# A transformer layer on eight cores: the opening of the first out-projection is rearranged

**Profiler page.** How to read it: one execution, slowest core, us unless ns; L and a number is a source line. 1 busy time by engine, 2 the same in 40 slices (tenths; PEclk the granted TensorE clock), 3 DMA queues, 4 the chain that set the end, 5 groups by cost and what they waited for, 6 DMA issues and landing times.

```text
span 1338.4 us, 17530 instructions; the slowest of 8 cores (1327.5 to 1338.4 us)
## 1 busy us (share of the span) xinstructions
PE 1306.4 (98%) x6475; PEld 1084.4 (81%) x6475; DVE 769.8 (58%) x1082; ACT 573.0 (43%) x907; POOL 379.2 (28%) x277
## 2 busy tenths in 40 slices
PE   9999999999999789999999999999999999999997
PEld 7888888888888567888877988989888888877886
DVE  5965445545455378797775324324543443189986
ACT  5423333333333143445676323223532121377875
POOL 0655655556654003030114423222122100010000
PEclk9999999999999889999999999999999999999999
DMA  7252344333333699664565213113511113389993
GB/s 222 69 172 98 126 126 134 100 113 121 123 106 116 182 282 290 190 211 142 167 219 155 79 43 116 54 57 95 186 47 48 32 48 95 116 277 332 339 330 115
DMA packets 78868, 196.58 MB, mean 147 GB/s; under 512 B 9536, under 2 KB 14016, under 8 KB 78784
## 3 DMA queue, kind: packets, MB, share of 16 engines
q1 hardware_dynamic: 77344, 190.75, 44.9%
q10 hardware_dynamic: 1440, 4.72, 1.2%
HBM read 168.96 MB, written 26.48 MB: 146 GB/s over the span
## 4 chain that ended last, share of the span: by engine, by line
PE 85%; DVE 6%; DMA 5%; ACT 1%; issue 1%; SPq 1%; POOL 0%; ACTq 0%; DVEq 0%; POOLq 0%
PE bank L1540 23%; PE bank L165 16%; PE bank L166 16%; PE bank L167 16%; PE bank L2929 2%; PE bank L2933 2%; PE bank L2930 2%; DMA w_raw<-s_rows 2%; DVE hT_lo L2605 1%; PE bank L2533 1%; PE bank L2520 1%; DMA ffn_lo_raw<-in_units 1%; DVE w_lo L2605 1%; DMA ffn_s_tile<-g_rows 1%; DMA ffn_x<-in_xT 1%
## 5 line engine op out<-in xcount | busy, mean ns | idle before, releaser
L148 DVE TENSOR_TENSOR w_lo<-w_raw,w_hi 128x1024 fp32r<-128x1024 f32 (+1 forms) x106 | 121.3, 1151 | 132.9 <-ACT w_hi L1478 117.5
L165 PE MATMUL bank<-w_hi,hT_hi 128*128 128x512 f32 x436 | 175.6, 403 | 15.2 <-DVE hT_lo L1147 15.1
L166 PE MATMUL bank<-w_lo,hT_hi 128*128 128x512 f32 x436 | 173.0, 397 | 0.0
L167 PE MATMUL bank<-w_hi,hT_lo 128*128 128x512 f32 x436 | 172.8, 396 | 0.0
L1540 PE MATMUL bank<-hT_hi,w_hi 128*128 128x512 f32 (+2 forms) x448 | 160.3, 358 | 0.0
L1540 PE MATMUL bank<-hT_lo,w_hi 128*128 128x512 f32 (+2 forms) x448 | 158.2, 353 | 0.0
L1540 PE MATMUL bank<-hT_hi,w_lo 128*128 128x512 f32 (+2 forms) x448 | 157.4, 351 | 0.0
L165 PEld LDWEIGHTS bank<-w_hi,hT_hi 128*128 128x128 f32 x436 | 83.9, 192 | 34.5 <-DVE w_lo L148 17.1
L167 PEld LDWEIGHTS bank<-w_hi,hT_lo 128*128 128x128 f32 x436 | 83.8, 192 | 18.3
L166 PEld LDWEIGHTS bank<-w_lo,hT_hi 128*128 128x128 f32 x436 | 83.9, 192 | 16.8
L1540 PEld LDWEIGHTS bank<-hT_hi,w_hi 128*128 128x128 f32 x448 | 84.4, 188 | 14.9 <-issue 4.6
(11 more groups left out here) (411 smaller groups left out, 2970.4 us busy)
## 6 DMA issues: line engine op xcount, KB each, us to landing
w_raw<-in_units SPq DMA_DIRECT2D x138, 512.0 KB, 4.5
acc<-in_units SPq DMA_DIRECT2D x36, 512.0 KB, 18.4
more_raw<-in_units SPq DMA_DIRECT2D x36, 512.0 KB, 18.0
g_rows<-ffn_tiles SPq DMA_DIRECT2D x44, 256.0 KB, 3.2
w_raw<-in_units SPq DMA_DIRECT2D x34, 256.0 KB, 6.6
s_rows<-ffn_s_tile SPq DMA_DIRECT2D x31, 256.0 KB, 2.1
w_raw<-s_rows SPq DMA_DIRECT2D x24, 256.0 KB, 3.7
w_raw<-g_rows SPq DMA_DIRECT2D x22, 256.0 KB, 5.4
```

Source lines behind the costliest of these rows:

```text
L148: dve.tensor_tensor(self.lo[:, ring_slot(u), 0:width], tile, self.hi[:, ring_slot(u), 0:width].bitcast(F32), ALU.subtract).then_inc(self.r ...
L165: pe.matmul(out, s_hi, m_hi, start=start and x == 0, stop=False, skip_group_check=onto)
L166: pe.matmul(out, s_hi, m_lo, start=False, stop=False, skip_group_check=onto)
L167: last = pe.matmul(out, s_lo, m_hi, start=False, stop=stop and x == n - 1, skip_group_check=onto)
```

**Old kernel.**

| | before |
|---|---|
| time, median of 2 runs | 1337.79 us (1337.74 to 1337.84) |
| time of the profiled execution | 1340.22 us |
| its span, slowest core (core 3) | 1338.4 us |
| spans of the other cores | 1327.5 to 1334.9 us |
| PE busy | 1306.4 us (98%) |
| DVE, ACT, POOL busy | 769.8, 573.0, 379.2 us |
| mean granted TensorE clock, core 3 | 0.992 |
| time PE waited for `hT_lo` of line 1147 | 15.1 us in 5 waits, the longest 4.4 us |

**Computes.**

```python
def _swiglu(x, w_in, w_out):
    a, u = jnp.split(x @ w_in, 2, axis=-1)
    return (jax.nn.silu(a) * u) @ w_out
...
h = _layer_norm(ALPHA * h + 0.5 * _swiglu(h, ffn1_w_in[i], ffn1_w_out[i]), ln1_g[i], ln1_b[i])
```

**Patch.**

- The three tiles of `out_raw` are allocated ahead of `y` and `positions`, so that they lie over places of `odd_hi`, which holds the high weight forms of the odd pairs (the last pair is one); the forms get another order there (`ODD_HI_PLACE`). `OUT_RAW_OVER` names the product of the last pair after which each tile may be loaded.
- The loads of steps 4, 5 and 6 stand right behind the stores of the pair before the last, each behind that one product; steps 7 and 8 follow. All five stood behind the last product, the last stores and a wait for them.
- The T3 weight blocks of steps 4 to 10 leave `load_step` and get loads and semaphores of their own, partly behind later steps; their T1 sums on VectorE move two steps back (`T1_AFTER`). A ring place that holds the left block of such a step is given back when its T1 is made.
- The blocks of the first four steps get a semaphore each and stand at other steps.
- The row sums of the last two pairs are made in four tiles (`s_tile`, `s2_last`, `s4_last`, `s1_last`), and the right half of the pair before the last is kept in `right_last`. A reload of it from DRAM goes, with the wait before it, and three stores stand together behind the load of step 12.
- Waits for stores stand at the loads and operations that need them. The first four reloads of the input (`X_AGAIN`) move four steps back.
- Some tiles of the attention stage are allocated in another order (not shown), and the first half of the X12 form takes its places from `ODD_HI_PLACE` (not shown).

```diff
--- before.py
+++ after.py
@@ -338,7 +338,7 @@
         return 1
-    return 1 + (PRODUCT_ORDER[n // K2] not in (P5, P7)) + (RAW_SLOTS <= n < K2)
+    return 1 + (PRODUCT_ORDER[n // K2] not in (P5, P7))
@@ -347,11 +347,12 @@
-T1_BEHIND = 8
+T1_BEHIND, T1_AFTER = 8, 2
 SUM_OPS = []
 for at in range(4, 3 * K2):
     x = at + 1 - K2
-    SUM_OPS += [("T1", at)] * (at < K2) + [("T2", x)] * (0 <= x < K2) + [("T4", at - 2 * K2)] * (at >= 2 * K2) + [("T3", x)] * (0 <= x < K2)
+    SUM_OPS += [("T2", x)] * (0 <= x < K2) + [("T4", at - 2 * K2)] * (at >= 2 * K2) + [("T3", x)] * (0 <= x < K2)
+    SUM_OPS += [("T1", at - T1_AFTER)] * (RAW_SLOTS <= at - T1_AFTER < K2)
     SUM_OPS += [("T1", at - T1_BEHIND)] * (0 <= at - T1_BEHIND < RAW_SLOTS)
@@ -420,6 +421,13 @@
+ODD_HI_PLACE = {P7: 0, P3: 1, P4: 2, P2: 3, P1: 4, P6: 5, P5: 6}
+
+OUT_RAW_OVER = (P5, P5, P2)
+
+
+RIGHT_BLOCK_IN, BLOCKS_IN = 7, 14
+
 ODD_BYTES = FORMS * HALF * F32_BYTES
@@ -449,8 +457,8 @@
         arena = K.arena_place
+        W.out_raw, W.out_raw_ready = sb("out_raw", [P, MORE_OUT, DM]), K.ring_ready[:MORE_OUT]
         y, positions = sb("y", [P, 4, HALF]), sb("positions", [P, ROPE_COLS], I32)
-        W.out_raw, W.out_raw_ready = sb("out_raw", [P, MORE_OUT, DM]), K.ring_ready[:MORE_OUT]
         u_sums, rest = sb("u_sums", [P, 4, HALF]), sb("rest", [P, 2, HALF])
@@ -512,7 +520,7 @@
         def w_form(p, j):
-            return (odd_hi, odd_lo, odd_raw)[0][:, j, :] if p % 2 else even_hi[:, j, :], odd_lo[:, j, :] if p % 2 else even_lo[:, j, :]
+            return odd_hi[:, ODD_HI_PLACE[j], :] if p % 2 else even_hi[:, j, :], odd_lo[:, j, :] if p % 2 else even_lo[:, j, :]
...
@@ -554,8 +562,11 @@
-        s_made, gated_in, s4_out, t_in, added = x_sum, x_in[1], x_in[0], x_in[2:4], x_diff
-        S_MADE, GATED_IN, S4_OUT, T_IN, ADDED = 6, 16, 32, 16, 3
+        s_made, gated_in, s4_out, added = x_sum, x_in[1], x_in[0], x_diff
+        S_MADE, GATED_IN, S4_OUT, ADDED = 6, 16, 32, 3
+
+        right_last = first_sum[0]
+        s2_last, s4_last, s1_last = first_sum[1], silu_left, p5_sum[1]
         left_in = [[K.ring_ready[2 * p + row] for row in range(2)] for p in range(EARLY_PAIRS)]
@@ -650,7 +661,7 @@
             def store_right(p):
-                sp.dma_start(K.g_rows[p, :, right], g_right).then_inc(right_stored, 16)
+                sp.dma_start(K.g_rows[p, :, right], right_last if p == LAST_PAIR - 1 else g_right).then_inc(right_stored, 16)
@@ -688,6 +699,11 @@
+            def store_last_sums():
+                for n, (kind, src, done) in enumerate(((P6, s2_last, gated_out), (P3, s4_last, s4_out), (P5, s1_last, gated_out))):
+                    sp.wait_ge(s_made, s_count(K2 - 1, n + 2))
+                    store_s(kind, K2 - 1, src, done)
+
             def store_sums(p):
@@ -702,6 +718,8 @@
                         sp.wait_ge(tok_ready, X_SPLITS + m + 1)
+                        if RAW_SLOTS <= m < K2:
+                            sp.wait_ge(t_made, SUM_AT["T1", m])
                 if what == "fill":
@@ -712,18 +730,24 @@
                 elif n == K2:
+                    sp.wait_ge(gated_out, 48 * (K2 - 1))
+                elif n == 2 * K2 - 1:
                     sp.wait_ge(gated_out, 48 * K2)
+                elif n == 2 * K2:
+                    sp.wait_ge(left_stored, 16 * FT)
+                elif n == 4 * K2:
                     sp.wait_ge(s4_out, S4_OUT + 16 * K2)
+                elif n == 6 * K2:
+                    sp.wait_ge(right_stored, 16 * FT)
                 W.load_step(sp, at, right, rows_of(n))
-                if RAW_SLOTS <= n < K2:
-                    sp.dma_start(weight_sum("T3", n), W.dram[out_unit(n), :, right]).then_inc(W.raw_place(FIRST_UNIT + at)[1], 16)
+
+            def load_right_block(x):
+                sp.dma_start(weight_sum("T3", x), W.dram[out_unit(x), :, right]).then_inc(K.ring_ready[RIGHT_BLOCK_IN + x - RAW_SLOTS], 16)
             def load_blocks(x):
-                if x >= 2:
-                    sp.wait_ge(t_in[x % 2], T_IN + 32 * (x // 2))
                 for kind, cols in (("T1", left), ("T3", right)):
-                    sp.dma_start(weight_sum(kind, x), W.dram[out_unit(x), :, cols]).then_inc(t_in[x % 2], 16)
+                    sp.dma_start(weight_sum(kind, x), W.dram[out_unit(x), :, cols]).then_inc(K.ring_ready[BLOCKS_IN + x], 16)
@@ -782,23 +806,35 @@
             store_sums(LAST_PAIR - 1)
-            store(LAST_PAIR)
-
-            made(sp, LAST_PAIR, P4)
-            sp.wait_ge(right_stored, 16 * FT)
-            sp.wait_ge(left_stored, 16 * FT)
+
             for at in range(RAW_SLOTS, RAW_RING):
+                made(sp, LAST_PAIR, OUT_RAW_OVER[at - RAW_SLOTS])
                 load_step(at)
-            store_s2_s4(K2 - 1)
             for at in range(RAW_RING, RAW_RING + 2):
                 load_step(at)
-            store_s1(K2 - 1)
-            for at in range(RAW_RING + 2, len(STEPS)):
+            store(LAST_PAIR)
+            made(sp, LAST_PAIR, P4)
+            load_right_block(4)
+            for at in range(RAW_RING + 2, RAW_RING + 4):
+                load_right_block(at - 4)
                 load_step(at)
+            load_right_block(7)
+            load_blocks(0)
+            for at in range(K2, len(STEPS)):
+                load_step(at)
+                if at < K2 + 3:
+                    load_blocks(at - K2 + 1)
+                if at == K2:
+                    load_right_block(8)
+                    load_right_block(9)
+                if at == K2 + 1:
+                    store_last_sums()
+                    sp.wait_ge(left_stored, 16 * FT)
+                    sp.wait_ge(right_stored, 16 * FT)
+                    load_right_block(10)
                 if at == SIDE_LOADS:
+                    sp.wait_ge(gated_out, 48 * K2)
                     side.loads(sp)
-                if 0 <= at - RAW_RING - 2 < RAW_SLOTS:
-                    load_blocks(at - RAW_RING - 2)
                 if 0 <= at - T4_OUT < K2:
@@ -955,6 +991,8 @@
                 if at == COPY_AT:
+                    act.wait_ge(s4_out, S4_OUT + 16 * K2)
+                    act.wait_ge(left_stored, 16 * FT)
                     for t in range(4):
@@ -1007,15 +1045,17 @@
                 pool.wait_ge(p7_kept, kept(p))
-                pool.wait_ge(right_stored, 16 * p)
-                pool.wait_ge(s_made, s_count(p // 2, p % 2))
+                last = p == LAST_PAIR
+                pool.wait_ge(right_stored, 16 * (p - last))
+                pool.wait_ge(s_made, s_count(p // 2, p % 2 - last))
                 pool.tensor_tensor(g_right, p5_sum[p % 2], p7_sum, ALU.add).then_inc(right_step, 1)
                 pool.wait_ge(right_step, p57_made(p))
                 pool.wait_ge(combined, u_made(p))
                 pool.tensor_tensor(g_right, g_right, u_sum, ALU.add).then_inc(right_step, 1)
                 pool.wait_ge(right_step, c22_made(p))
                 pool.wait_ge(right_silu, p + 1)
-                pool.tensor_tensor(g_right, g_right, silu_right, ALU.mult).then_inc(right_step, 1)
+                gated = right_last if p == LAST_PAIR - 1 else g_right
+                pool.tensor_tensor(gated, g_right, silu_right, ALU.mult).then_inc(right_step, 1)
@@ -1126,7 +1166,17 @@
                 dve.wait_ge(gated_out, 48 * x)
-                dve.tensor_tensor(s_tile, g_left, g_right, ALU.subtract).then_inc(s_made, 1)
+                dve.tensor_tensor(s_tile, g_left, right_last if x == K2 - 1 else g_right, ALU.subtract).then_inc(s_made, 1)
+
+            def last_sums():
+                x = K2 - 1
+                dve.wait_ge(right_step, g_right_made(LAST_PAIR))
+                dve.wait_ge(s_made, s_count(x, 1))
+                dve.tensor_tensor(s2_last, g_right, s_tile, ALU.subtract).then_inc(s_made, 1)
+                dve.wait_ge(g_left_made, kept(LAST_PAIR))
+                dve.wait_ge(s_made, s_count(x, 2))
+                dve.tensor_tensor(s4_last, g_left, s2_last, ALU.subtract).then_inc(s_made, 1)
+                dve.tensor_tensor(s1_last, right_last, g_right, ALU.add).then_inc(s_made, 1)
@@ -1149,9 +1199,10 @@
                 if kind == "T1" and x < RAW_SLOTS:
-                    dve.wait_ge(t_in[x % 2], T_IN + 32 * (x // 2 + 1))
+                    dve.wait_ge(K.ring_ready[BLOCKS_IN + x], 32)
                     ins = dve.tensor_tensor(tile, weight_sum("T3", x), tile, ALU.subtract)
                 elif kind == "T1":
+                    dve.wait_ge(K.ring_ready[RIGHT_BLOCK_IN + x - RAW_SLOTS], 16)
                     W.arrived(dve, FIRST_UNIT + x)
@@ -1257,12 +1308,9 @@
             c21(p)
-            s2_s4_of(K2 - 1)
             for at in range(4, len(STEPS) + EARLY):
                 x = at + 1 - K2
-                if at < K2:
-                    weights_sum("T1", at)
                 if 0 <= x < K2:
@@ -1272,10 +1320,12 @@
                     weights_sum("T3", x)
+                if RAW_SLOTS <= at - T1_AFTER < K2:
+                    weights_sum("T1", at - T1_AFTER)
```

(44 more changed lines are left out.)

**Predicted.** TensorE was taken to bound nearly the whole kernel, so its idle time in the out-projection's opening is paid in full. Of 24.2 us lost, 7 stay and 17 come back: 1337.8 - 17 = 1321 us, between 1316 and 1332.

**Effect.**

| | before | after |
|---|---|---|
| time, median | 1337.79 us (6 runs: five from 1335.23 to 1338.83, one of 1427.76) | 1323.91 us (7 runs, 1323.09 to 1325.67) |
| time of the profiled execution | 1340.22 us | 1323.73 us |
| its span, slowest core | 1338.4 us (core 3) | 1321.9 us (core 6) |
| spans of all cores in it | 1327.5 to 1338.4 us | 1319.2 to 1321.9 us |

The cores, which lay up to 10.9 us apart, now end within 2.7 us of each other.

The account below looks back on a forecast made before the run.

Parts of the forecast that it names:

- Where the loss lay and what it was: Out-projection's opening, core 3: TensorE idle or at lower clock loses 20.4 us (448 to 490 us) and 3.8 us (510 to 530 us).
- the T3 blocks leave the way to the first steps: Out-projection's first steps: VectorE sat 6.5 and 3.7 us for T3 blocks; the change takes them off the low parts' way.
- 7 us stay on the slowest core through crowding: Out-projection's opening: T1 and T3 blocks, row-sum stores, steps 11 to 14 crowd, about 5 MB; 7 us of loss left.
- The rival of the forecast: Steps 11 to 14: crowding only moves the stall there, T1 sums delay low parts; 26 us lost, 1340 us; no separate chance.
- 17 of 24.2 us come back: Out-projection's opening, slowest core: 17 us of the 24.2 us loss is regained, 1337.8 - 17 = 1321 us.

**Why the prediction came out right, and what it had wrong.**

The forecast was 1321 us, between 1316 and 1332 us; the time was 1323.9 us.

**The main cause.** The change is faster because five steps' operands, 2.6 MB, are loaded while the last pair's matmuls still run. Before, no load was issued for 17.9 us there, and after 448 us the transfer engines were busy 0.83 to 0.97 of their time while TensorE waited. With the loads of those five steps alone put back behind the last stores the median core (the median span of the cores in all executions) took 8.5 us more, of the 11.6 us by which the change shortens it; with two of the five steps put back it took 3.2 us more. The cost goes with the amount moved, about 1.7 us a step. Each step is also two issues of the sync engine, and no run separates these from the bytes.

**Where the loss lay and what it was: right.** The forecast counted matmuls: 97 where 189 fit on the slowest core between 448 and 490 us, and 73 where 90 fit from 510 to 530 us, 24.2 us in all, idle time and lower clock together. After, those stretches hold 157 and 90 on its slowest core. Over all eight cores the median of this loss fell from 18.2 to 6.7 us, 11.5 us, and the median core gained 11.6 us.

**That the T3 blocks leave the way to the first steps: right, small.** VectorE waited 6.5 us for the first of them before. After, the low parts of steps 4 to 6 are made at 441 to 447 us without a wait for a block. The parts of the change beside the early loads and the removed reload are together worth about 1.2 us on the median core, less than the spread of the cores; the blocks alone were not tried.

**That 7 us stay on the slowest core through crowding: right, the amount in part by luck.** The forecast left 7 us without working it out. The slowest core after lost 7.1 us from 470 to 490 us, 4.2 us of it idle; the cores lost 6.2 to 8.4 us. TensorE waited at step 12 for low parts that stood in VectorE's order behind a sum whose block took 11.6 us to land. With three row-sum stores, 768 KB together, moved from ahead of that block to behind it, the wait fell to 1.85 us and the kernel took 1320.0 and 1320.4 us. That shows crowding, and that about 4 us of the rest could still be had.

**The rival of the forecast, that the stall only moves to steps 11 to 14: half right.** It did move to step 12, but at 7 us and not at 26 us.

**That 17 of 24.2 us come back, taken from the median time: too large by 3 us.** This is the term that was mis-sized; from median to median it measured 13.9 us. The 24.2 us were those of core 3 in one execution that took 1340.2 us, and the 17 us were taken from the median time of 1337.8 us. From its own execution's time the sum is 1340.2 - 17 = 1323.2 us, and that execution against the one after is 16.5 us. The other cores of that profile lost less. The windows of core 6 before have 61 + 69 matmuls from 448 to 490 us, a loss of 59 x 0.222 = 13.1 us:

```profile
448.00:470.00 22.00, 17.08 (x61) 13.10 (x62) 11.35 (x18) 6.12 (x11) 0.00 (x0) 0.84 0.91 276
470.00:490.00 20.00, 17.43 (x69) 13.92 (x70) 17.26 (x29) 9.53 (x18) 0.00 (x0) 0.91 1.01 318
```

The time is that of the slowest core, which is another one from execution to execution, and in the kernel after all cores have the same wait, 4.1 to 4.5 us, and end within 2.7 us.

**What the forecast left out: the reload.** Row sums that needed one stood in the chain of waits of core 3 before, with 8.2 us for a store and 5.0 us for the reload:

```profile
447.39 8.16 DMA s_rows<-ffn_s_tile
455.56 0.02 issue
455.57 5.04 DMA ffn_s_tile<-g_rows
```

Put back alone (behind the loads of steps 4 to 10), with the early loads kept, they stopped the sync engine for 5.9 us and VectorE for 8.8 us, and the median core took only 1.0 us more; without the early loads 1.8 us more. So leaving it out did little harm, as far as that place shows, but a reader of the chain alone would have given it far too much.

**What to carry to other kernels.**

When transfers are the limit for a stretch after a change of stage, ask how many bytes can cross before the stage begins: here each 512 KB moved ahead was worth 1.6 to 1.7 us, near the 1.8 us that it takes at the measured 290 GB/s, while one other order of the same bytes inside the stretch (the first block ahead of the other loads) was worth nothing. But one block that an in-order engine waits for is worth placing by itself: moving 768 KB of stores from ahead of it to behind it gave 4.0 us. A forecast for the slowest core has to take the loss and the base from the same execution.

**What the runs showed that was not expected.**

- With the reload put back, a wait of 9 us on VectorE and of 6 us on the sync engine cost the median core 1.0 us: TensorE had the parts of steps 4 to 6 ready and waited 2.6 us at most for step 7.
- On core 6 of the kernel after, issuing one transfer took the sync engine 0.33 to 0.43 us from 426.7 to 432.2 us and up to 1.2 us at 452.6 us, with the transfer engines full. Full engines are not the only case: one issue at 440.7 us took 1.5 us, with the engines at 0.69 of their time. Between 452.6 and 460.3 us the sync engine did little but issue, and a share of the last block's lateness lies there: in the kernel with later row-sum stores it went out 1.2 us sooner, of the 2.0 us that it landed sooner.
- The spread of the cores fell with the loss: the middle half of the spans is 3.9 us wide before and 1.5 us after.
